# Attention: nine key tiles turned, split and multiplied in groups of three, three and three

### What is the reference?

```python
def diff_attend(q, k, v, lam):
    ...
    def block(qi):
        s = jnp.einsum('bqhcd,bkhcd->cbhqk', qi, k).astype(jnp.float32) * scale
        p = jax.nn.softmax(s, axis=-1)
        a = (p[0] - lam * p[1]).astype(v.dtype)
        return jnp.einsum('bhqk,bkhv->bqhv', a, v)
    ...
def diff_head_out(o, g, subln, lam_init, w_out):
    b, n = o.shape[:2]
    o = rms_norm(o, subln) * (1.0 - lam_init)
    return gated_out(o.reshape(b, n, D_INNER), g, w_out)
```

### Which lines change?

A query tile's nine key tiles are turned, split and multiplied in groups of three in place of four, four and one. The context query tile keeps its one group. The order of the calls on each engine stays.

```diff
@@ -1488,7 +1488,7 @@
         STEPS = 2 * TT
 
         def groups(m):
-            return [(KT - 1,)] if m % TT == TT - 1 else [(0, 1, 2, 3), (4, 5, 6, 7), (8,)]
+            return [(KT - 1,)] if m % TT == TT - 1 else [(0, 1, 2), (3, 4, 5), (6, 7, 8)]
 
         before = [0]
         for m in range(STEPS):
```

### What did one profiled run look like?

One profiled execution on the slowest core, in us unless ns is written; L12 is line 12 of the kernel. 1 busy time (PEld: TensorE's weight loads), 2 busy tenths in 40 slices (PEclk: granted clock), 3 DMA queues, 4 the chain that ended last, 5 costly groups with the idle time before them and its releaser, 6 DMA issues. The chain is left out here.

```text
span 2469.0 us, 33935 instructions
## 1 busy us (share of the span) xinstructions
PE 2245.1 (91%) x13793; PEld 2146.8 (87%) x13793; DVE 1133.2 (46%) x1559; ACT 777.5 (31%) x1321; POOL 161.4 (7%) x68
## 2 busy tenths in 40 slices
PE   6799979979996999799899999969999999987996
PEld 1799957979995999799899999969888888877995
DVE  2735196365114544344422211117777777764112
ACT  3421043214113212111221212116666666654111
POOL 0200000000102112112200000000000000000100
PEclk9899889899997999899999999989999999998998
DMA  6544154176223354455553422143444443107224
GB/s 281 192 171 156 72 191 166 52 274 234 100 72 146 101 157 115 157 142 145 137 194 122 155 104 93 71 176 139 162 163 162 162 147 129 69 3 268 90 82 172
DMA packets 124594, 353.48 MB, mean 143 GB/s; under 512 B 12624, under 2 KB 62928, under 8 KB 116304
## 3 DMA queue, kind: packets, MB, share of 16 engines
q1 hardware_dynamic: 123344, 347.41, 40.9%
q10 hardware_dynamic: 1152, 4.72, 0.5%
HBM read 237.23 MB, written 114.82 MB: 143 GB/s over the span
## 5 line engine op out<-in xcount | busy, mean ns | idle before, releaser
L445 PE MATMUL p_ps<-p_h_hi,p_w_hi 128*128 128x384 f32 x1536 | 354.3, 338 | 47.6 <-DVE p_h_lo L545 33.1
L445 PE MATMUL p_ps<-p_h_lo,p_w_hi 128*128 128x384 f32 x1536 | 352.7, 337 | 0.0
L445 PE MATMUL p_ps<-p_h_hi,p_w_lo 128*128 128x384 f32 x1536 | 352.0, 337 | 0.0
L445 PEld LDWEIGHTS p_ps<-p_h_hi,p_w_hi 128*128 128x128 f32 x1536 | 277.1, 190 | 51.5 <-issue 28.5
L445 PEld LDWEIGHTS p_ps<-p_h_lo,p_w_hi 128*128 128x128 f32 x1536 | 277.6, 190 | 0.0
L445 PEld LDWEIGHTS p_ps<-p_h_hi,p_w_lo 128*128 128x128 f32 x1536 | 277.0, 190 | 0.0
L1304 PE MATMUL o_ps<-o_y_hi,o_w_hi 128*128 128x384 f32 x768 | 176.7, 337 | 35.1 <-DVE o_w_lo L1358 31.8
L1658 ACT ACTIVATE a_e<-a_ps,a_nmax 128x1152 f32<-128x1152 f32 (+1 forms) x143 | 161.3, 1128 | 72.9 <-DVE a_nmax L1724 72.9
L1609 PE MATMUL a_ps<-a_v_hi,a_at_hi 128*128 128x256 f32 x584 | 177.9, 305 | 5.6 <-DVE a_g L1779 4.1
L1724 DVE TENSOR_REDUCE a_nmax<-a_ps 128x1 f32<-128x1152 f32 (+1 forms) x143 | 176.2, 1232 | 7.5 <-PE a_ps L1572 4.6
L1304 PE MATMUL o_ps<-o_y_lo,o_w_hi 128*128 128x384 f32 x768 | 175.8, 336 | 0.0
(11 more groups left out here) (223 smaller groups left out, 3879.2 us busy)
## 6 DMA issues: line engine op xcount, KB each, us to landing
p_w_raw<-w_in_dram SPq DMA_DIRECT2D x40, 1024.0 KB, 5.8
g_dram<-p_stage SPq DMA_DIRECT2D x32, 576.0 KB, 3.0
f_w_raw<-w_u_dram SPq DMA_DIRECT2D x32, 512.0 KB, 3.4
o_w_raw<-w_out_dram SPq DMA_DIRECT2D x32, 512.0 KB, 4.0
f_g<-g_dram SPq DMA_DIRECT2D x8, 1152.0 KB, 7.8
y_dram<-f_y SPq DMA_DIRECT2D x8, 1152.0 KB, 5.3
x_dram<-o_x_new SPq DMA_DIRECT2D x16, 576.0 KB, 4.8
q_hi_dram<-p_cut_hi SPq DMA_DIRECT2D x32, 288.0 KB, 4.3
```

The source lines that it names most:

```text
L445: mm = pe.matmul(ps[:, 4 * b + c, 0:CH], a, x[:, c * CH:(c + 1) * CH], start=(d == 0 and j == 0), stop=(d == DT - 1 and j == 2))
```

### What were the times without the change?

| what | value |
| --- | --- |
| time, median of 3 runs | 2469.31 us (2468.28 to 2469.77) |
| the profiled execution | 2470.78 us, span 2469.0 us |
| TensorE matmul busy | 2245.1 us (91%) |
| VectorE busy | 1133.2 us (46%) |
| ScalarE busy | 777.5 us (31%) |
| mean granted TensorE clock | 0.95 |
| attention, 1800 to 1900 us of the span | PE 93.41, DVE 77.85, ACT 67.02 us busy, clock 1.00 |

### What was expected?

The prediction took TensorE to set the attention's pace, with VectorE's instruction order deciding whether it waits. A loss of 0.60 us in each of 56 steps made 33.6 us, giving 2503 us, range 2490 to 2514.

### Faster or slower?

Change in run time: +1.2%.

| | before | after |
| --- | --- | --- |
| time, median | 2469.54 us (2468.28 to 2470.88) | 2499.57 us (2497.88 to 2504.28) |
| ratio, 95% interval | | 1.0125 (1.0107 to 1.0142) |
| span of the profiled execution | 2469.0 us | 2498.3 us |
| first to last square sum of the attention | 544.83 us | 575.58 us |

The changed kernel is 30.0 us slower. The square sum of a step's output is the first thing that ScalarE does when a tile's matmuls are over (line 1678), once per query tile; from the first to the last of its 72 there are 30.75 us more, so the whole difference is made within the attention.

The account below looks back on a forecast made before the run.

Parts of the forecast that it names:

- The direction: Whole kernel: slower, chance 0.91, against 0.05 for within 0.2% and 0.04 for faster.
- the wait: Attention, ordinary step: TensorE waits about 0.35 us for the last low half, with nine matmuls behind it where there were three.
- The step of an ordinary tile: Attention, full scores ahead: next scores start at 1835.31 against 1834.71, 0.60 us more per step.
- the second high half's start: Attention step: stays at 1831.39 since the exponential ahead doesn't move; that high half is over 0.11 us earlier.
- The count: Attention: 7 of 8 full query tiles in each of 8 heads pay, 56 steps, 33.6 us.
- the maximum that stands before it: VectorE, ordinary step: maximum of the scores ahead starts at 1832.37; the last low half follows 1.27 us later, at 1833.64.
- the step with the short maximum: Attention, eighth full query tile of a head: maximum over one context tile only leaves slack, so nothing was counted.
- The way to the other side: Attention: shorter first turns and splits remove 0.1 us waits in 64 steps, last low half in time, 2463 us; faster 0.04.

### Why was the prediction right, and which terms were off?

The prediction said slower by 33.7 us, to 2503 us in a range of 2490 to 2514, because VectorE could not deliver a last low half of three tiles in time and nine matmuls would stand behind it. The kernel took 2499.57 us against 2469.54, 30.0 us more. The direction and the wait were foreseen rightly; that the size came so close is in part luck, as two errors of opposite sign show below.

**The main cause: the last of three groups became three tiles instead of one, and its low half comes too late with nine matmuls behind it.** TensorE waits for it 20.0 us in 64 waits, a line that the kernel before does not have, and an ordinary step grows from 7.91 to 8.41 us. When the low half was brought forward, with the third group turned early into other banks and subtracted ahead of the maximum, the wait was gone and the time fell from 2499.6 to 2483.5 us. With a last group of two tiles it was 2480.35 us. The second part of the loss is the last group's longer turn, 0.18 us a step; it is read from the starts in the trace, and no run isolates it.

**What a step pays, by the starts of TensorE's weight loads.** The value matmuls with the waits inside them take 3.64 us in place of 3.23: 0.41 us, of which 0.38 is the gap before the last nine and the rest a short wait of the third turn. (By starts the gap is 0.38 us; the view of waits counts 0.32 for it, from the end of the last weight load.) The third turn takes 0.28 in place of 0.10 us, 0.18 more. From the start of the scores to the second turn there are 0.13 us less, since the first turn is shorter. The second turn is shorter by a transpose as well, but that gives nothing: TensorE then stands for the gate on VectorE, 0.41 us where it was 0.27, and the stretch from the second turn to the first value matmul even went from 0.69 to 0.73 us. The sum is 0.41 + 0.18 - 0.13 + 0.04 = 0.50 us.

**The step of an ordinary tile was put at 0.60 us and is 0.50.** The prediction kept the second high half's start where it was, on the ground that the exponential ahead of it does not move. The exponential did not move, 3.28 us behind the start of the scores in both kernels, but the cast starts 4.50 us behind it in place of 4.59: before it had also waited for the second turn, whose four transposes ended at 1831.35 in the step that began at 1826.80; that turn now has one transpose less. So the second low half came 0.19 us earlier and not 0.11, and the last low half was ready at 7.30 us of the step and not at 7.39. The rest of the 0.10 us is rounding in the starts that were added up. The count was off too. Of the 56 steps at 0.60 us, which made 33.6, only 40 are ordinary ones, five to a head, and they lost 21.0 us together; the other 16 lie at the change of heads. This is the mis-sized term.

**What holds the low half was half right.** The prediction named the maximum that stands before it, and in the kernel before that was the whole of it: the last high half was ready 0.38 us before the maximum let go. With three tiles the maximum still holds the low half, but so does a second chain of the same length: the third turn comes after the second low half, because both use one PSUM bank, and after the first group's matmuls on TensorE; then come the cast and the subtraction. With the maximum moved behind the low half, the low half still started 1.70 us behind the second one (1.73 with the maximum in between), and the time rose to 2538.4 us for the late maximum. With the third group turned into other banks and ahead of those matmuls, but the maximum left in its place, an ordinary step stayed at 8.40 us and the kernel at 2498.4. Only both together freed it. The Trainium skill's page PSUM — Partial Sum Buffer, in its section "PSUM bank collisions raise a hardware error", asks that accesses to one bank by different engines be ordered by semaphores; the trace agrees in so far as the third turn in the step with the short maximum idles 0.39 us and starts at 1718.43, right behind the second low half, which ends at 1718.38. What happens without the order no run here shows.

**The step with the short maximum was counted as nothing and lost most.** In the one step per head in which the tile ahead is the context tile, the prediction saw slack. It took 7.60 us before and 8.39 after, 0.79 more, 8 times: about 6.3 us. VectorE waits 0.95 us for the cast there. The prediction weighed only the maximum; in the same step of the kernel before, VectorE already stood idle 0.52 us for the cast. The other steps around the change of heads pay about 0.06, 0.31 and 0.31 us, and the first ordinary one of a head 0.62. A head sums up to 4.10 us (69.33 to 73.43), the 71 steps to 30.75: 21.0 in ordinary steps, 6.3 in those with the short maximum, 3.5 in the rest. So the steps that the prediction counted lost 22.7 us in place of 33.6, those that it put at nothing lost 8.1 (the rest are steps of the context tile), and the two errors nearly cancelled.

**The way to the other side did not come about.** The prediction's rival had shorter first turns and splits take away TensorE's waits at a turn for a low half, to 2463 us. In an ordinary step the first value matmul did come earlier, 4.49 us into the step and not 4.58, but 0.59 us were lost behind it. Over the whole kernel those waits went up, from 26.3 to 29.3 us.

### What carries over to other kernels?

When work is cut into groups that pass from TensorE through two other engines and back, what counts is the last group: its round trip must fit behind its own turn and the matmuls of the group before. In the changed kernel three tiles took 1.68 us from the third turn's start to the end of the low half (1831.68 to 1833.36), and TensorE had 1.36 us of work in that time; with two tiles last it was 1.34 us (1748.44 to 1749.78) against 1.28; in the kernel before, with one tile, 1.34 us (1832.82 to 1834.16, the wait for the maximum in it) against 1.53. So large groups first and a small one last (4, 4, 1) left no wait before the last matmuls where equal groups cost 0.5 us a step. Before charging a wait to the instruction that stands ahead of it on the same engine, look for a step in which that instruction is short; if the wait is still there, a second chain holds it, and an experiment must take away both to show a gain. The Trainium skill's Perfetto Trace Analysis, in the section Optimizing Scalar/DVE Operations, says that where VectorE isn't saturated but makes bubbles on other engines, smaller instructions may let work end sooner; no run here changes the number of pieces, but at the same number the kernel whose last piece was smallest was the fastest, so what the runs bear out is that for the piece that is waited for.

### What did the runs show of the hardware?

The cast and the subtraction cost a fixed part and one per column: for one, two, three and four tiles of 128 columns the cast took 0.257, 0.37, 0.480 and 0.586 us, the subtraction 0.278, 0.42, 0.548 and 0.680. So the cutting 3, 3, 3 takes VectorE 1.644 us and 4, 4, 1 takes 1.638, no difference. TensorE's granted clock was 1.00, the higher of its two levels (2.4 GHz), in the stretch from 1700 to 2200 us in the kernel before, after and in all four experiments, with PE busy from 88 to 94% there; the waits did not cost any clock. At that clock a 256-column value matmul with its own weight load takes 0.12 us, 3.23 us for 27 without a gap.
